# A mixture-of-experts layer on one core: the request for an expert's biases is moved behind the gather of the next rows

### Which function is being tuned?

```python
def _moe(h, w_router, b_router, w_e_gate, b_e_gate, w_e_up, b_e_up, w_e_down, b_e_down):
    logits = (xf @ w_router + b_router).astype(jnp.float32)
    top_v, top_i = lax.top_k(logits, TOP_K)
    gates = jax.nn.softmax(top_v, axis=-1).astype(dt)
    ...                                   # group the 4160 assignments by expert, in blocks of 128 rows
    def expert_block(args):
        e, toks, wts = args
        xb = xf[toks]
        gt = jnp.minimum(xb @ w_e_gate[e] + b_e_gate[e], SWIGLU_LIMIT)
        up = jnp.clip(xb @ w_e_up[e] + b_e_up[e], -SWIGLU_LIMIT, SWIGLU_LIMIT)
        act = (up + 1.0) * (gt * jax.nn.sigmoid(gt * SWIGLU_ALPHA))
        return (act @ w_e_down[e] + b_e_down[e]) * wts[:, None]
    ...
    out = jnp.zeros((T, d), dt).at[row_tok].add(ys.reshape(P, d))

h = _rmsnorm(h + moe, lnf_g)              # the 16 meta tokens are dropped
```

### What was edited?

In the wide rounds the gather with its wait moves ahead of the wait for `ov_used` and `get_biases`. In the narrow rounds the same order as before is written in other words. Nothing else changes.

```diff
                 pool.sem_inc(pool_passed, 1)
 
+                pool.wait_ge(xT_ps[3 if wide else 1], r + 2)
+                gather(r + 2, wide)
+
                 if wide:
                     pool.wait_ge(ov_used, r * NPIECE + 10)
-                    pool.sem_inc(pool_passed, 1)
-                    get_biases(r + 1)
-                    pool.wait_ge(xT_ps[3], r + 2)
-                    gather(r + 2, wide)
                 else:
-                    pool.wait_ge(xT_ps[1], r + 2)
-                    gather(r + 2, wide)
                     pool.wait_ge(piece_used, r * NPIECE + 10 + NRING)
-                    pool.sem_inc(pool_passed, 1)
-                    get_biases(r + 1)
+                pool.sem_inc(pool_passed, 1)
+                get_biases(r + 1)
                 pool.wait_ge(y_read[0], r * 2 + 4)
```

### Where does the old version spend its time?

One profiled execution on the slowest core, in us unless ns is written; L12 is line 12 of the kernel. 1 busy time (PEld: TensorE's weight loads), 2 busy tenths in 40 slices (PEclk: granted clock), 3 DMA queues, 4 the chain that ended last, 5 costly groups with the idle time before them and its releaser, 6 DMA issues.

```text
span 2943.5 us, 56358 instructions
## 1 busy us (share of the span) xinstructions
PE 2738.0 (93%) x21531; PEld 2341.5 (80%) x21531; DVE 1808.3 (61%) x2016; ACT 1372.3 (47%) x1527; POOL 484.0 (16%) x520
## 2 busy tenths in 40 slices
PE   7999999989898999989499999999999999999993
PEld 6797887979798999866377777877778888888883
DVE  3455556465422111234466766766789999999996
ACT  2323223232221111134355655556567777777775
POOL 1010101001000000112413223233222222122210
PEclk9999999999999999999699999999999999999997
DMA  3000000000012112142467767777799999999998
GB/s 109 22 2 9 15 2 22 2 22 1 8 43 57 44 43 64 31 128 70 174 253 255 278 253 263 265 255 271 257 375 386 381 377 381 381 381 381 380 381 274
DMA packets 143647, 536.94 MB, mean 182 GB/s; under 512 B 17905, under 2 KB 71511, under 8 KB 90557
## 3 DMA queue, kind: packets, MB, share of 16 engines
q1 hardware_dynamic: 123005, 492.74, 44.6%
q0 software_dynamic: 20544, 42.74, 5.8%
HBM read 501.01 MB, written 34.42 MB: 182 GB/s over the span
## 4 chain that ended last, share of the span: by engine, by line
PE 83%; DMA 5%; DVE 5%; issue 4%; ACT 2%; SPq 0%; POOL 0%; DVEq 0%; POOLq 0%; ACTq 0%
PE bank L859 31%; PE bank L2042 12%; PE bank L2043 12%; PE bank L2044 12%; PE bank L2051 4%; DMA raw_first<-in_w_e_down 3%; PE bank L855 2%; PE bank L2020 2%; PE bank L935 2%; PE bank L2078 1%; PE bank L1954 1%; PE bank L1956 1%; PE bank L1955 1%; PE bank L2030 1%; PE bank L910 1%
## 5 line engine op out<-in xcount | busy, mean ns | idle before, releaser
L1869 DVE TENSOR_TENSOR w_lo<-raw_first,w_hi 128x2048 fp32r<-128x2048 f32 x275 | 619.0, 2283 | 77.4 <-ACT w_hi L1646 76.6
L1646 ACT ACTIVATE w_hi<-raw_first 128x2048 fp32r<-128x2048 f32 x276 | 529.5, 1918 | 212.7 <-DMA raw_first<-in_w_e_up 55.3
L2042 PE MATMUL bank<-w_hi,x_hi 128*128 128x512 f32 x1088 | 434.5, 399 | 2.5 <-ACT yo_rows L1694 2.5
L2044 PE MATMUL bank<-w_hi,x_lo 128*128 128x512 f32 x1088 | 425.9, 391 | 0.0
L2043 PE MATMUL bank<-w_lo,x_hi 128*128 128x512 f32 x1088 | 425.8, 391 | 0.0
L1869 DVE TENSOR_TENSOR w_lo<-raw_rest,w_hi 128x2048 fp32r<-128x2048 f32 x136 | 308.8, 2284 | 18.4 <-ACT w_hi L1646 18.2
L1646 ACT ACTIVATE w_hi<-raw_rest 128x2048 fp32r<-128x2048 f32 x136 | 260.6, 1917 | 120.1 <-PE bank L2078 44.8
L859 PE MATMUL bank<-xm_hi,ring_hi 128*128 128x260 f32 x896 | 261.9, 292 | 16.2 <-DVE dz L811 8.2
L859 PE MATMUL bank<-xm_lo,ring_hi 128*128 128x260 f32 x896 | 255.0, 285 | 0.0
L859 PE MATMUL bank<-xm_hi,ring_lo 128*128 128x260 f32 x896 | 255.0, 285 | 0.0
L2042 PEld LDWEIGHTS bank<-w_hi,x_hi 128*128 128x128 f32 x1088 | 205.4, 189 | 52.2 <-issue 10.4
(11 more groups left out here) (378 smaller groups left out, 4707.1 us busy)
## 6 DMA issues: line engine op xcount, KB each, us to landing
raw_first<-in_w_e_up SPq DMA_DIRECT2D x138, 1024.0 KB, 6.2
raw_first<-in_w_e_gate SPq DMA_DIRECT2D x70, 1024.0 KB, 6.4
raw_rest<-in_w_e_gate SPq DMA_DIRECT2D x70, 1024.0 KB, 4.8
raw_first<-in_w_e_down SPq DMA_DIRECT2D x68, 1024.0 KB, 7.3
raw_rest<-in_w_e_down SPq DMA_DIRECT2D x68, 1024.0 KB, 8.4
ring<-in_w_in SPq DMA_DIRECT2D x40, 512.0 KB, 3.9
hn_d<-hn SPq DMA_DIRECT2D x10, 416.0 KB
h_d<-h_all SPq DMA_DIRECT2D x10, 416.0 KB
```

Source lines behind the costliest of these rows:

```text
L1646: nc.scalar.activation(w_hi[:, j % NRING, :, :], raw_piece(j), ACT.Copy).then_inc(hi_done, 1)
L1869: nc.vector.tensor_tensor(w_lo[:, j % NRING, :, :], raw_piece(j), w_hi[:, j % NRING, :, :].bitcast(f32), ALU.subtract).then_inc(lo_done, 1)
L2042: nc.tensor.matmul(ps[:, :], hi, w_hi[:, slot, k, :], start=start and k == 0, stop=False)
L2044: ins = nc.tensor.matmul(ps[:, :], lo, w_hi[:, slot, k, :], start=False, stop=stop and k == HK - 1)
```

### What were the times without the change?

| | us |
|---|---|
| median of 3 runs | 2943.55 |
| lowest, highest | 2937.17, 2945.11 |
| the profiled execution's own time | 2945.11 |
| its span (first to last instruction) | 2943.5 |
| wide rounds, from about 1449 to about 2140 | 690 |
| narrow rounds, from about 2140 to about 2890 | 750 |

### Did it help?

Slower: a run takes 2.5% more time than it did.

| | us |
|---|---|
| kernel before, median of 4 runs | 2942.8 |
| changed kernel, median of 4 runs (lowest, highest) | 3016.2 (3012.2, 3020.2) |
| ratio, with its 95% interval | 1.0252 (1.0232 to 1.0273) |
| span before, span of the changed kernel | 2943.5, 3005.8 |

The changed kernel is 2.5% slower. Of the change of 85 us that was forecast, 73 us came.

A forecast was written before the change was run, and what follows sets the result against it. PE was taken to bound wide and narrow rounds. Stall 68 plus clock 25 minus relief 8 gave 85 us on 2945.1, 3030 us; with the runs' median 1.6 us lower, 3028 us, range 2989 to 3058.

The forecast's parts named there:

- PE sets the time, so a wait of PE counts in full: Each microsecond PE stands still in a wide round lengthens the result, unless a wait PE already has shrinks by as much.
- The gather gains nothing by going first: On POOL in wide rounds: the gather waits for the fourth transpose, not the bias request, so no gain at the head.
- Where the request comes: On POOL: biases requested 0.2 us behind the gather's last issue, at 1613.5, 1.9 us ahead of PE's matmul at 1615.44.
- The stall, 5.2 us a round, 68 us: PE waits for the late biases at L2075, 5.2 us in each of 13 wide rounds, 68 us in all.
- The order of landing: In POOL's queue the biases can't pass the gathered rows and land behind them; 0.9 us behind in the prologue.
- the load on the DMA engines: Argument around the longer-landing rival (9.5 us everywhere, 120 us, 3064 us; chance 0.08): in the prologue the engines also filled all raw buffers.
- The price on the page DMA: Bandwidth & Descriptors of the Trainium skill: Bias transfer of 24 KB in an estimated 2.1 us: stall about 0.2 us a round, 3 us in all; no-stall chance 0.03.
- The rival by which the biases pass the rows: Biases land in their usual 5.8 us: stall 3.9 us, smaller clock drop, 62 us in all, 3006 us; chance 0.15.
- The clock, 25 us: PE's granted clock falls to half behind each stall, costing 1.9 us a round over 13 wide rounds, 25 us.
- The relief, -8 us: PE's 10.8 us behind `a_lo` shrink in wide rounds because later PE lets weight loads land sooner against it: 8 us back.

The follow-up runs named there:

- work in the stall: Changed kernel with 16 matmuls of 128x512, into a bank nobody reads, ahead of PE's wait for the biases in the wide rounds: 2998.9 us, ratio 1.0202.
- fewer weights: Changed kernel, but SP's two weight pieces at the end of wide rounds bring only 16 of 128 partitions: 2948.4 us, ratio 1.0034.
- fewer rows: Changed kernel, but the gather of x_rows in the wide loop reads only 16 of 128 rows: 3006.7 us, ratio 1.0226.
- the stall alone: Kernel before, POOL's list untouched, with 19 unread matmuls of 128x512 ahead of PE's wait for the biases in each wide round: 2984.9 us, ratio 1.0144.
- light scatters: Kernel before, but the adding scatters of the wide rounds carry 16 of 128 rows each: 2928.1 us, ratio 0.9952.
- two moved steps: Kernel before, wide rounds: ACT copies x_ov ahead of a_ov, and the overflow activations' transpose and copy come one piece later: 2916.2 us, ratio 0.9921.

### Why was the prediction right, and where it was not?

*PE sets the time, so a wait of PE counts in full: held.* From the first gate bias of the wide rounds to the first of the narrow ones the kernels take

```profile
1455.44 0.40 PE L2078 MATMUL bank<-bias_t,kind_row 128*128 128x512 f32 x1
2147.04 0.40 PE L2078 MATMUL bank<-bias_t,kind_row 128*128 128x512 f32 x1
...
1450.59 0.40 PE L2075 MATMUL bank<-bias_t,kind_row 128*128 128x512 f32 x1
2209.41 0.50 PE L2075 MATMUL bank<-bias_t,kind_row 128*128 128x512 f32 x1 [1.30 <-DMA bias_t<-bias_d]
```

691.6 us before and 758.8 us changed, 67.2 us more, in which the 57.8 us of new waiting stand whole.

*The gather gains nothing by going first: held.* The run with the biases asked for by SP shows it: within the interval of no change.

*Where the request comes: nearly.* It was put at 0.2 us behind the gather's last issue and comes with no gap (1615.28 + 1.71 = 1616.99). It was thought to be 1.9 us ahead of PE; PE came to the wait at 1623.59 - 4.12 = 1619.47, 2.5 us behind the request, because the gather's issues took 0.3 us less (1610.52 to 1616.99 is 6.5 us, have 6.7) and there was no gap.

*The stall, 5.2 us a round, 68 us: 0.8 us a round too long, 10 us in all.* It is 4.4 us, 57.8 in all. The order of landing that the prediction argued for holds. The overflow rows issued just ahead land at 1615.28 + 7.2 = 1622.5, the biases behind them at 1616.99 + 6.56 = 1623.55. They were 0.1 to 0.7 us behind these rows in the same round of the runs with work in the stall, with fewer weights and with fewer rows. The rule of the Trainium skill that it took as support (DMA: Bandwidth & Descriptors, section on queues) agrees with that. What was mis-sized is the landing of the overflow rows themselves, on which the sum rested: 8.8 us at the median before, 7.3 in the changed kernel. The weight pair from SP comes 4.6 us behind the slot list there and 3.6 us before (1610.20 to 1606.58). Where it comes after 3.6 us again, in the run with work in the stall, the rows land after 8.7 us and the biases after 7.3; the prediction's 5.2 us of stall stand for a landing at 7.1. Why SP issues the pair 1 us later in the changed kernel is open.

For this landing the prediction argued from the gathered rows alone; the load on the DMA engines stands only among its rivals. The runs show the weights as the larger part, 4.0 us against 0.9. They were in its sum unseen, because it took the landing from rows that had the same weights beside them. That part is luck: where the weights stand elsewhere, as in the round at 2080, the biases land 2.31 us after their request, with the overflow rows just ahead of them all the same.

*The rivals.* The price on the page DMA: Bandwidth & Descriptors of the Trainium skill (Anatomy of one DMA; an estimated 2.1 us for 24 KB) would have said no stall. The trace of this kernel does not agree beside the weights, with some 6.6 us at the median, and comes near it in the one round where the weights had landed, with 2.31 us. The rival by which the biases pass the rows and take their usual 5.8 us falls by the order of landing. The time does not decide against it: its 3006 us lie 10 us below the 3016 measured, the forecast 12 us above. The measured stall lies between the two, since the biases land after 6.6 us and not 7.1, and PE is 2.5 us behind the request and not 1.9.

*The clock, 25 us: held.* Near 23 us by the run with work in the stall. The traces give a check: of the 67.2 us by which the wide rounds grew, 57.8 are the stall and -10.8 the wait behind `a_lo`. The 20.2 left are the clock behind the stalls less the two drops that stood behind waits for `a_lo` before (1.7 us each, 3.4 together, by the prediction's reading of the earlier trace rows), so about 24. (The prediction read the earlier trace rows as 0.50 for 5.8 us "and more"; they end at 792, and in the 6 us behind that the granted clock is 1.00. Nothing in its sum hangs on it.)

*The relief, -8 us: right in kind, too small.* The wait behind `a_lo` went wholly, 10.8 us, and its drops of the clock with it, about 14 us (10 to 14 us came back in the kernel with the stall alone). Its cause, the scatters beside the weight loads, is shown by the run with light scatters.

Together: 57.8 + 23 - 14 = 67 us, as the wide rounds of the traces have it. The sum of 85 us was too high by the stall's 10, the relief's 6 and the clock's 2 us. The medians have 73 us; the 6 us between are not accounted for. The spans have only 62, since the part ahead of the experts, which is the same in both kernels, ran 4.8 us shorter in the profiled execution of the changed one (1450.59 against 1455.44 at the first gate bias); at 3007.4 us that execution is quicker than the other four.

### What carries over to other kernels?

A request that has slack where it stands is not free to move: compare its new issue plus its landing with the instant at which the reader asks, and take the landing from the new neighbourhood. When a small transfer is slow, look at what every queue has in flight, not only at what stands ahead of it in its own. And a wait of the bounding engine is worth a look of its own: two moved steps took 24 us off the kernel before, while the gather's new place alone gained nothing.

### What did the runs show of the hardware?

A transfer of 24 KB issued from POOL landed after 3.3 us beside a light load from SP, and after 7.3 us beside 2 MB of it that was issued at the same place. With 448 KB fewer ahead of it in POOL's own queue it landed after 6.4 us. A transfer of 0.2 KB took 6.84 us right behind such a 2 MB load, and the 24 KB took 2.31 us 10.4 us behind one. Behind stalls of PE of some 4 us the granted clock was 0.72 over 6 us, and filling them with matmuls whose results nobody reads made the kernel 0.5% faster.
